# Pacing the modulation chunks of a two-layer hybrid decoder differently, and holding back the first expert gathers

### What is the reference?

```python
c_act = jax.nn.silu(c)
for l in range(2):                                  # DEPTH
    mod = c_act @ ada_w[l] + ada_b[l]               # (1024) x (1024, 6144): the modulation
    sh_m, sc_m, g_m, sh_f, sc_f, g_f = jnp.split(mod, 6, axis=-1)
    h = _rmsnorm(x, norm_mix_g[l]) * (1.0 + sc_m[:, None]) + sh_m[:, None]
    cols = h @ w_in[l]
    y_a = diff_attention(cols[..., :DIFF_COLS], ...)
    y_b = rwkv7_time_mix(cols[..., DIFF_COLS:DIFF_COLS + RWKV_COLS], ...)
    y_c = forgetting_attention(cols[..., DIFF_COLS + RWKV_COLS:], ...)
    mix = jnp.concatenate([y_a, y_b, y_c], axis=-1) @ w_out[l]
    x = x + g_m[:, None] * mix
    h = _rmsnorm(x, norm_ffn_g[l]) * (1.0 + sc_f[:, None]) + sh_f[:, None]
    x = x + g_f[:, None] * peer_ffn(h, peer_wq[l], peer_subkeys[l], peer_u[l], peer_v[l])
return _rmsnorm(x, final_norm_g)

def peer_ffn(...):   # per 128 tokens: 8 heads x 16 experts = 128 rows of u and v per token
    q = (hc @ wq).reshape(PEER_CHUNK, PEER_HEADS, 2, PEER_HALF)
    ...              # scores against subkeys, two top-16, then a top-16 of the 256 sums -> eidx, gate
    u = jnp.take(u_tab, eidx, axis=0)
    coef = gate * jax.nn.gelu(jnp.einsum('thkd,td->thk', u, hc))
    return jnp.einsum('thk,thkd->td', coef, jnp.take(v_tab, eidx, axis=0))
```

### Which lines change?

The number of chunks done before each next segment becomes 0.7 up to segment 28 (1.3 before), 1.5 up to 44 and 0.7 up to 56 (1.0 before for both), and 4.0 from there on (1.5 before). GpSimd now waits ahead of its fourth gather of an expert row until TensorE has finished five of the eight query products of phase 0 (PH is 8); the last piece of the query weights waits for the same event.

```diff
@@ def lead_pace():
     due, out = 2.0 * KD, [1] * (2 * KD - 1) + [2]
     for seg in range(2, SEGMENTS):
-        due += 1.3 if seg <= 28 else 1.0 if seg <= 56 else 1.5
+        due += 0.7 if seg <= 28 else 1.5 if seg <= 44 else 0.7 if seg <= 56 else 4.0
         out += [seg] * (int(min(due, ADA_CHUNKS)) - len(out))
     return out + [SEGMENTS] * (ADA_CHUNKS - len(out))
@@ gpsimd
             for k in range(PHASES * SEL):
                 if k % TOPK == 0:
                     pool.wait_ge(s["idx_ready"], k // TOPK + 1)
+                if k == 3:
+                    pool.wait_ge(s["q_out"], PH - 3)
                 q = ADA_SLOTS + k
                 pool.wait_ge(slot_free[q % RING], q // RING)
```

### What does the profiler show before the change?

How to read it: one execution, slowest core, us unless ns; L and a number is a source line. 1 busy time by engine, 2 the same in 40 slices (tenths; PEclk the granted TensorE clock), 3 DMA queues, 4 the chain that set the end, 5 groups by cost and what they waited for, 6 DMA issues and landing times.

```text
span 1837.9 us, 26377 instructions
## 1 busy us (share of the span) xinstructions
PE 1314.2 (72%) x9588; PEld 769.6 (42%) x9588; DVE 1398.9 (76%) x3327; ACT 663.5 (36%) x1634; POOL 517.6 (28%) x564
## 2 busy tenths in 40 slices
PE   2768787787877866787877867787877865555554
PEld 2657675453544534453444534443544531111111
DVE  5878588999974747999965748999965769985554
ACT  2313114444832233445732135336732233231112
POOL 2110012232332222232323232232422233343331
PEclk9875688897998987898988978898988977777777
DMA  9993669998999998999999999998999999999996
GB/s 393 421 396 139 229 240 403 401 415 352 361 420 421 421 420 355 383 414 367 400 421 421 420 420 372 393 422 339 378 421 421 421 421 420 404 405 421 421 421 261
DMA packets 97010, 706.42 MB, mean 384 GB/s; under 512 B 10992, under 2 KB 11504, under 8 KB 13296
## 3 DMA queue, kind: packets, MB, share of 16 engines
q0 software_dynamic: 80640, 587.24, 78.6%
q1 hardware_dynamic: 16240, 117.50, 15.7%
HBM read 703.64 MB, written 1.05 MB: 383 GB/s over the span
## 4 chain that ended last, share of the span: by engine, by line
DVE 43%; DMA 28%; PE 18%; issue 6%; ACT 4%; POOL 0%; DVEq 0%; ACTq 0%; POOLq 0%
DMA ringmem<-in_peer_uv_dram,eidx 23%; DVE ringmem L1451 15%; PE psum L785 5%; DMA W<-in_w_groups_dram 3%; PE psum L661 3%; PE psum L420 2%; DMA ringmem<-in_ada_pairs_dram 2%; DVE coef L1464 2%; DVE ringmem L1095 1%; PE psum L648 1%; DVE cand L1166 1%; DVE cand L1168 1%; DVE eid L1169 1%; DVE attn L1237 1%; DVE ast L1238 1%
## 5 line engine op out<-in xcount | busy, mean ns | idle before, releaser
L785 PE MATMUL psum<-ringmem,diag 64*64 64x512 f32 x4096 | 612.6, 724 | 280.8 <-ACT diag L1066 280.5
L387 POOL DMA_INDIRECT ringmem<-in_peer_uv_dram,eidx x512 | 492.0, 961 | 1082.3 <-PE psum L785 967.6
L1451 DVE SCALAR_TENSOR_TENSOR ringmem<-ringmem,psum 128x1024 f32<-128x1024 f32 x512 | 613.1, 1219 | 240.7 <-DMA ringmem<-in_peer_uv_dram,eidx 227.4
L785 PEld LDWEIGHTS psum<-ringmem,diag 64*64 64x64 f32 x4096 | 151.8, 154 | 605.8 <-ACT diag L1066 399.9
L1066 ACT ACTIVATE diag<-K,coef 128x128 f32<-128x128 f32 x512 | 176.5, 393 | 259.3 <-DVE coef L1464 258.9
L1058 ACT ACTIVATE coef<-dots 128x2 f32<-128x2 f32 x256 | 52.0, 203 | 509.9 <-DVE ringmem L1451 509.2
L420 PE MATMUL psum<-hT,W 128*128 128x128 f32 x1344 | 183.8, 298 | 40.4 <-DMA W<-in_w_groups_dram 22.1
L420 PEld LDWEIGHTS psum<-hT,W 128*128 128x128 f32 x1344 | 172.8, 210 | 83.5 <-issue 39.3
L1095 DVE SCALAR_TENSOR_TENSOR ringmem<-ringmem,diag 128x1024 f32<-128x1024 f32 x96 | 115.5, 1223 | 23.6 <-DMA ringmem<-in_ada_pairs_dram 21.4
L661 PE MATMUL psum<-hT,W 128*128 128x128 f32 x1024 | 126.1, 280 | 7.1 <-ACT hT L835 7.1
L661 PEld LDWEIGHTS psum<-hT,W 128*128 128x128 f32 x1024 | 120.1, 195 | 22.3 <-issue 12.2
(11 more groups left out here) (243 smaller groups left out, 1599.9 us busy)
## 6 DMA issues: line engine op xcount, KB each, us to landing
ringmem<-in_ada_pairs_dram POOLq DMA_DIRECT2D x48, 1024.0 KB, 18.4
W<-in_w_pieces_dram SPq DMA_DIRECT2D x48, 1024.0 KB, 9.4
W<-in_w_groups_dram SPq DMA_DIRECT2D x24, 1536.0 KB, 11.6
W<-in_w_groups_dram SPq DMA_DIRECT2D x12, 1024.0 KB, 9.7
ringmem<-in_peer_uv_dram,eidx POOLq DMA_INDIRECT x512, 14.9
W<-in_w_groups_dram SPq DMA_DIRECT2D x4, 1040.0 KB, 9.2
attn<-in_subkeys_t_dram SPq DMA_DIRECT2D x4, 1024.0 KB, 9.4
K<-in_consts_dram SPq DMA_DIRECT2D x1, 1546.0 KB, 18.3
```

The source lines that it names most:

```text
L387: nc.gpsimd.indirect_dma_start(slot(k), None, rows, bass.IndirectOffsetOnAxis(ap=eidx[:, ph % 2, m:m + 1], axis=0)).then_inc(row_landed[q ...
L785: mm = nc.tensor.matmul(acc_part(r, half), diag[d, k % DIAGS, d], slot(k)[d, D + half * 512:D + (half + 1) * 512], start=(k % SEL == 0), s ...
L1451: ins = v.scalar_tensor_tensor(out=u, in0=u, scalar=1.0, in1=hrep, op0=ALU.mult, op1=ALU.mult, accum_out=dots[:, j:j + 1])
```

### How long did it take before?

| what | value |
|---|---|
| time, median of 3 runs | 1841.66 us (1837.55 to 1845.47) |
| profiled execution: own time | 1839.77 us |
| profiled execution: span | 1837.9 us |
| TensorE busy | 1314.2 us (72%) |
| VectorE busy | 1398.9 us (76%) |
| ScalarE busy | 663.5 us (36%) |
| GpSimd busy | 517.6 us (28%) |
| moved by the 16 DMA engines | 706.42 MB, mean 384 GB/s |
| granted TensorE clock, mean | 0.851 |

### What happened to the run time?

New time over old: 1.0089, so slower.

The changed kernel takes 1857.61 us (median; 1855.54 to 1859.9) against 1841.06 us for the kernel before beside it: a ratio of 1.0089, 95% interval 1.0064 to 1.0114, slower by 16.5 us. The profiled execution has a span of 1858.1 us at a mean granted clock of 0.844.

The account below looks back on a forecast made before the run. The prediction took only the lead to change, bounded by where VectorE has idle time to hide its 96 chunks. Terms -15 + 5 - 2.5 + 13 = 0.5 us gave 1841 us, range 1828 to 1853.

Parts of the forecast that it names:

- Sixteen chunks fewer beside the projections give 15 us: Projections: 16 fewer chunks free 20 us of DMA engines and of VectorE; TensorE's share caps the gain at 15 us.
- Attention takes eight more chunks for 5 us: Attention: eight more chunks are 10 us of VectorE work, of which 5 us were added to the time.
- State and output projection give back 2.5 us: State and output projection: four chunks fewer, half of them on the chain, gain 2 to 3 us.
- Twelve more chunks in the queries cost 13 us: Queries: twelve more chunks are 14 us of VectorE, nearly all on the path, adding 13 us.
- The wait in front of the fourth gather costs nothing: Fourth gather, in the queries: no cost, since TensorE has long passed its fifth query when the first indices come.
- The later start of the rows cancels: Expert rows: they start later, but last weight pieces and next weight groups are out of their way, about cancelling.
- The strongest way to the other side: Front gains 20 us, attention hides its chunks: near 1830 us; mirror, front gains 8 us, dry row stream: near 1852 us.

### Why was the prediction wrong?

The prediction was 1841 us, 1828 to 1853, most likely no change; the changed kernel takes 1857.6 us, against 1841.1 us before.

The main cause: the change takes VectorE's modulation work out of the projections at the start of the lead, where VectorE ends up waiting for TensorE anyway, and puts it into attention and queries, which VectorE bounds almost throughout. Beside the projections VectorE's idle time grew from 24.4 to 39.6 us, by 15.2 us, and the first expert row began 16.1 us later (301.1 us against 285.0 us). With only twelve passes of the same size added to VectorE in the queries of the kernel before, nothing else changed, the first row began at 300.8 us and the kernel took 1858.6 us. With nearly all of VectorE's work on the last twelve chunks of the changed kernel left out instead, and the gathers from the fourth on held until the last query product, the first row began at 287.1 us and the kernel took 1848.2 us.

Point by point:

- **"Sixteen chunks fewer beside the projections give 15 us": wrong, and the step that failed.** The stage became 5.1 us shorter in this pair of profiles, 8.0 us in the mean over the nine kernels whose projections run at the one rate or the other (five at the new, four at the old). (The pacing, cut to whole chunks, leaves out seventeen.) Two things were taken too high. First, the 16 DMA engines stayed full up to 100 us: they moved 421 to 424 GB/s from 60 to 100 us, as GpSimd goes on loading slots into the ring ahead of VectorE, and the ninth weight group, asked for at 98.9 us, landed 10.2 us later (10.4 before). Only behind that did the transfers thin out, to 218 GB/s from 100 to 120 us, so that one group of ten gained much: in three other kernels with the same thinned projections the tenth landed in 5.1 to 5.7 us, against 9.1 us before. Second, what TensorE has left then stays: the last wait for weights ended 8.1 us earlier (109.2 us against 117.2 us), but TensorE then had 9.0 us of projections to do instead of 6.0. With no chunks at all beside the projections the engines fell to 351 and 232 GB/s, the tenth group landed in 4.8 us, and the stage ended 18.6 us earlier: the mechanism was right, and the sum took nearly its full worth for a thinning that reaches only the end of the stage. The Trainium skill, DMA: Bandwidth & Descriptors, section on queues, rings and completion order, says that each DMA engine takes turns between the queue rows that have work, a packet at a time. The trace agrees in kind: a group takes about twice as long with slots queued beside it.
- **"Attention takes eight more chunks for 5 us": right in kind, too small.** Eight more cost 8.1 us. VectorE was busy for 60.2 of 67.5 us there, 50.3 of 59.4 before: of 9.9 us of added work 1.8 fitted into idle time.
- **"State and output projection give back 2.5 us": too large.** Three chunks fewer, not four, gave 0.9 us: VectorE was idle for 26.7 of 59.8 us there, and that idle time grew to 29.4 us.
- **"Twelve more chunks in the queries cost 13 us": right,** 14.0 us measured. VectorE was busy for 53.0 of 55.4 us. The limit on the other side was missed, though it did not enter the sum: TensorE needs 41 us for the queries by itself. With the projections put back to the old rate, 12 chunks were left there, VectorE was done at 286.1 us and waited 9.3 us for TensorE, about 4 of them because two query products were slow, and the kernel took 1854.1 us. So with fewer chunks than it had that stage cannot fall below TensorE's 41 us, and with more it gets longer.
- **"The wait in front of the fourth gather costs nothing": right.** TensorE was through with its queries and the placing of h behind them at 286.5 us and the first gather was issued at 290.6 us. Without the wait the changed kernel took 1856.7 us; the wait added alone to the kernel before gave 1842.4 us against 1843.3 us.
- **"The later start of the rows cancels": right within the noise.** From the first row to the end the profiled executions took 1557.0 us after and 1552.9 us before, and 1552 to 1559 us in all the kernels tried. A difference of 4 us in that part can be neither shown nor excluded.
- **The strongest way to the other side** named a front that gains 8 us and a row stream that starts dry, at 1852 us. A front of about that size came (5.1 us in this pair, 8.0 in the mean). The row stream did not start dry: VectorE waited for no gathered row from 285 to 340 us. The time was lost in attention and queries instead.

Terms measured: -5.1 + 8.1 - 0.9 + 14.0 = 16.1 us. Forecast were -15 + 5 - 2.5 + 13 = 0.5 us. Ten of the 15.6 us of error lie in the projections and three in attention; with the mean of 8.0 us for the projections the first share is seven. A check on the total was at hand and was not made: VectorE's work in the lead is the same in both forms, so the lead can only get longer or shorter by VectorE's idle time. Stage by stage that changed by +15.2, -1.8, +2.6 and -0.3 us, 15.7 us of the 16.1. To believe in -15 was to believe that the idle time beside the projections would grow by no more than 5 us when 20 us of work left it; it grew by 15.

The Trainium skill, Perfetto Trace Analysis, section on optimization strategy, advises to find the engine most in demand in each regime, and the gaps on it. The trace agrees: VectorE's largest gap in the lead, 11.8 us before the first pair product, is the one that the change made longer, to 19.4 us.

### What carries over to other kernels?

When background work is paced beside a program of several stages, count the idle time of the engine that does it, stage by stage, before and after: its sum decides, and a stage that gets shorter by less than the work taken out of it is a loss if that work is paid in full elsewhere. Fewer background loads on a saturated DMA path shorten a waited-for load only if the path is out of saturation when that load is asked for; loads that fill a ring ahead kept it busy here until their consumer had done its last chunk of the stage. A stage in which two engines end together has no slack on either side: more work on one costs about in full, less gains nothing.

### What did the runs show of the hardware?

TensorE's last query was late when gathers were issued from 277.0 us on, during the queries: its matmuls end at 284.06 us by the records, its event was seen at 290.04 us, with no row in between that accounts for the 6.0 us. With the gathers from the fourth on held behind the last query, the next product followed as it usually does, 0.47 us after TensorE fell idle. With the projections at the old rate and gathers from 275.6 us on, two query products took 5.1 and 5.7 us in the chain of waits, where the others take 3.6 us. Yet in the kernel before, gathers from 266.4 us on delayed no query, nor did those from 264.6 us on in that kernel with the wait added. The Trainium skill, Perfetto Trace Analysis, summary of the profiler's window per engine type, says that TensorE's reported end is an estimate. The trace agrees so far, as the event came 6.0 us behind that end. What held TensorE up is open: only that holding the gathers back took it away, in one profile each.
